# Query block of w_in as f32 on the hardware queues, with the first five x tiles

**Trace summary.** The page is one execution under the profiler, slowest core; times in us unless marked ns, Lnnn a source line. Parts: engine busy times, 40 slices in busy tenths (PEclk is TensorE's granted clock), DMA queues, the critical chain, the costliest instruction groups (busy, mean ns, idle before and its releaser), DMA issues.

```text
span 823.9 us, 13693 instructions; the slowest of 8 cores (818.4 to 823.9 us)
## 1 busy us (share of the span) xinstructions
PE 799.1 (97%) x4441; PEld 402.7 (49%) x4441; DVE 371.6 (45%) x704; ACT 205.2 (25%) x443; POOL 176.1 (21%) x294
## 2 busy tenths in 40 slices
PE   6999999999999899999999999999999999999996
PEld 2455554444444444444555554444444465564653
DVE  1637888878975576332322322323322422322323
ACT  4174343334323321221001011011211211211212
POOL 3744335256424243201010000000000100000001
PEclk9999999999999999999999999999999999999998
DMA  9999867776769699996997985640500220400302
GB/s 203 169 210 199 200 157 216 217 165 186 214 129 128 174 192 184 177 227 125 234 173 184 194 171 149 121 154 26 178 1 1 81 99 1 150 5 27 128 1 78
DMA packets 98230, 115.94 MB, mean 141 GB/s; under 512 B 44529, under 2 KB 73329, under 8 KB 98162
## 3 DMA queue, kind: packets, MB, share of 16 engines
q1 hardware_dynamic: 59330, 73.11, 33.5%
q0 software_dynamic: 33648, 27.79, 25.0%
q10 hardware_dynamic: 5184, 14.16, 4.6%
HBM read 95.84 MB, written 35.72 MB: 160 GB/s over the span
## 4 chain that ended last, share of the span: by engine, by line
PE 83%; DMA 6%; DVE 5%; issue 3%; ACT 1%; SPq 1%; POOL 1%; DVEq 0%; POOLq 0%; ACTq 0%
PE pb L492 60%; PE pb L672 20%; DMA qkT<-qk_tok 2%; DMA w_in<-w_in 2%; DMA h_s<-hb 1%; DVE Ccp L874 1%; PE pT L509 1%; DMA identf<-ident 1%; PE pb L500 1%; DVE Ccp L871 1%; DVE u L949 1%; SPq L1268 1%; DVE oT L865 0%; DVE bnst L850 0%; PE pb L526 0%
## 5 line engine op out<-in xcount | busy, mean ns | idle before, releaser
L492 PE MATMUL pb<-h2T,gu 128*128 128x384 bf16 (+1 forms) x1760 | 326.2, 347 | 2.0 <-ACT sgg L809 2.0
L492 PEld LDWEIGHTS pb<-h2T,gu 128*128 128x128 bf16 x1760 | 172.1, 98 | 154.0 <-issue 2.5
L1029 DVE TENSOR_TENSOR aT<-pb,sgg 128x384 bf16<-128x384 f32 (+1 forms) x110 | 67.2, 611 | 234.6 <-PE pb L492 229.4
L809 ACT ACTIVATE sgg<-pb 128x384 bf16<-128x384 f32 (+1 forms) x110 | 58.6, 533 | 306.9 <-PE pb L492 299.6
L492 PE MATMUL pb<-h1T,w_in 128*128 128x512 bf16 x512 | 117.8, 380 | 1.2 <-ACT Ccp L756 0.7
L672 PE MATMUL pb<-wdnB,aT 128*128 128x512 bf16 (+1 forms) x490 | 103.6, 373 | 0.0
L1093 POOL TENSOR_SCALAR ms<-ss 128x1 f32<-128x1 f32 x50 | 13.0, 260 | 390.3 <-ACT junk L685 389.5
L1037 DVE TENSOR_TENSOR xr<-pb,xr 128x512 f32<-128x512 f32 (+1 forms) x69 | 47.2, 684 | 105.5 <-PE pb L672 105.5
L492 PE MATMUL pb<-w_in,h1T 128*128 128x512 bf16 x336 | 77.4, 379 | 2.1 <-DVE oT L967 1.4
L492 PEld LDWEIGHTS pb<-h1T,w_in 128*128 128x128 bf16 x512 | 48.9, 98 | 56.1 <-issue 2.9
L672 PEld LDWEIGHTS pb<-wdnB,aT 128*128 128x128 bf16 x490 | 48.0, 98 | 54.7
(11 more groups left out here) (123 smaller groups left out, 589.4 us busy)
## 6 DMA issues: line engine op xcount, KB each, us to landing
xr<-x_s SPq DMA_DIRECT2D x34, 512.0 KB, 6.8
xr<-x SPq DMA_DIRECT2D x18, 512.0 KB, 5.6
x_s<-xr ACTq DMA_DIRECT2D x17, 512.0 KB, 5.8
x_s<-xr SPq DMA_DIRECT2D x17, 512.0 KB, 3.6
y<-xr SPq DMA_DIRECT2D x16, 512.0 KB, 3.2
xin<-x SPq DMA_DIRECT2D x13, 512.0 KB, 5.6
gu<-w_gate POOLq DMA_DIRECT2D x11, 512.0 KB, 10.0
gu<-w_up POOLq DMA_DIRECT2D x11, 512.0 KB, 13.5
```

The lines of the kernel that those rows point to most:

```text
L492: ins = pe.matmul(bk[:, 0:N], lhsT=lhsT, rhs=rhs, start=(i == 0), stop=(i == len(chunks) - 1))
L809: act.activation(out=sgg[n % 2][:, 0:N], in_=bk[:, 0:N], func=AF.Silu).then_inc(free_sem(("f", g, fc, 0)), 1)
L1029: dve.tensor_tensor(out=aT[:, a_slot(g, fc), 0:N], in0=bk[:, 0:N], in1=sgg[FO[g, fc] % 2][:, 0:N], op=ALU.mult).then_inc(free_sem(("f", g, ...
```

**Old kernel.**

| | before |
|---|---|
| time, median of 3 runs | 825.08 us (823.52 to 826.16) |
| profiled execution, its own time | 825.51 us |
| its span, slowest core | 823.9 us |
| spans of the 8 cores | 818.4 to 823.9 us |
| PE, PEld busy | 799.1 us (97%), 402.7 us |
| DVE, ACT, POOL busy | 371.6, 205.2, 176.1 us |
| PE busy from 0 to 10, 10 to 20, 20 to 30, 30 to 40 us | 5.47, 8.33, 8.94, 9.02 us |
| PE busy from 40 to 60 us | 20.00 us |

**Computes.**

```python
def layer(x, conv_state, ret_state, pos0, norm1_g, w_in, conv_w, ret_gn_g, w_out,
          norm2_g, w_gate, w_up, w_down):
    h = rmsnorm(x, norm1_g)
    proj = h @ w_in                     # (.., 1024) @ (1024, 3584)
    q, k, v, g, bg, cg, xt = jnp.split(proj, splits, axis=-1)   # 7 blocks of 512
    qh = rotary(q.reshape(B, L, RET_HEADS, RET_HD), pos)
    kh = rotary(k.reshape(B, L, RET_HEADS, RET_HD), pos) * (RET_HD ** -0.5)
    ...
    o, R_new = retention_chunkwise(qh, kh, vh, ret_state.astype(jnp.float32))
    ...
    o_ret = (jax.nn.silu(g.astype(jnp.float32)) * o).astype(x.dtype)
    u = cg * xt
    ...
    o_conv = bg * conv_y
    x = x + jnp.concatenate([o_ret, o_conv.astype(x.dtype)], axis=-1) @ w_out
    h2 = rmsnorm(x, norm2_g)
    x = x + (jax.nn.silu(h2 @ w_gate) * (h2 @ w_up)) @ w_down
    return x, conv_new, R_new
```

**Change tried.** The query block is loaded as four f32 pieces of 512 KB (raw) on SyncE's and ScalarE's queues, between the x tiles 0 to 4, in the order of one list for each queue; each of these x tiles is split in column halves over the two queues. raw lies in the buffers of the rotation and the convolution, which are not yet in use. A new word c casts a piece to bf16 on VectorE. LOADS begins with the key block. The first group's words are in another order, and of the last M and H words some stand later, one pair in the first FFN passes.

```diff
@@ -43,17 +43,22 @@
 BQ, BK, BV, BG, BB, BC, BX = range(7)
 CONV_BLK = (BC, BX, BB)
 HALF = {"q": BQ, "k": BK}
-LOADS = ((BQ, 0, 4), 3, (BQ, 4, 8), 4, (BK, 0, 4), (BK, 4, 8), (BV, 0, 8), (BG, 0, 8), (BC, 0, 8), (BX, 0, 8), (BB, 0, 8))
-FIRST = ("K0*4 w0*7 Y0 X0 K0 Y0*2 X0 P0 w0*3 s0 q0 X0 K0 P0 s0*2 q0 K0 Y0 P0 s0*2 q0 X0 K0 s0*2 Q0*2 P0 Q0 X4 K0 Y4 Q0 s0*2 "
-         "k0*3 Q0 P4 Q0*2 K0*3 Q4*2 R0.00 Q0*3 R0.01 Q4 R0.02 R0.10 Z4 X1 G0*2 X1 Y1 R0.11 R0.03 Q0*2 P1 R0.12 C0*3 G0 R0.20 "
-         "X1 Y1 G0 R0.04 R0.21 C0 R0.13 Y1 P1 C0 R0.22 Q1 R0.30 C0 R0.31 G4 C0 R0.14 X1 C0 J4 C0 K0 R0.23 C0 R0.32 R0.33 "
-         "P1 C0 R0.24 C0 Q1 X2 Q1 S4 Y1 C4 Q1*2 R0.34 R1.00 Y2 S4 C4 Y2 Q1 G1 ")
+CAST_DVE = (0,1,2,3,)
+CAME = dict.fromkeys(range(7), 16)
+CAME[BQ] = 2
+SP_FIRST = "x0a id x1a q0 x2a q2 cs x3a x4a"
+ACT_FIRST = "x0b x1b q1 x2b q3 x3b x4b"
+LOADS = ((BK, 0, 4), (BK, 4, 8), (BV, 0, 8), (BG, 0, 8), (BC, 0, 8), (BX, 0, 8), (BB, 0, 8))
+FIRST = ("w0 X0 w0 Y0 w0*4 X0 P0 c0 w0 s0*2 X0 P0 s0*2 c0 Y0*2 K0 X0 c0 K0 s0*3 c0 q0 s0 P0 q0 Y0 K0 s0 Q0*2 X4 q0 P0 Q0 "
+         "K0 s0 Y4 k0*2 Q0 P4 k0 Q0*3 Q4 R0.00 Q0*2 K0 R0.01 Q4*2 X1 K0 Q0 R0.02 K0*2 Z4 R0.10 G0*2 X1 Q0 Y1 R0.11 "
+         "R0.03 P1 Q0 R0.12 C0 X1 Y1 C0*2 R0.20 G0*2 R0.04 C0 R0.21 P1 Y1 C0 K0 R0.13 Q1 R0.22 R0.30 C0 R0.31 X1 J4 G4 C0 "
+         "R0.14 C0*3 R0.23 R0.32 R0.33 P1 C0 R0.24 C0 Q1 X2 Q1 S4 Y1 C4 Q1*2 R0.34 R1.00 Y2 S4 C4 Y2 Q1 G1 ")
 SECOND = ("X2 R1.01 P2 G1 B0*2 P2 G1 N0 R1.02 N0 B0 C4 R1.10 P1 B0 M0 S4 J4 R1.03 J4 Q1 R1.11 M0 X2 G1 H0 S4 R1.12 X2 "
           "R1.04 C1 R1.20 Y2 R1.13 B0*2 H0 P2 Q1 C1 R1.14 Q1*2 B0 N0 Q1 N0 R1.21 B0 P3 R1.30 S4 P3 R1.22 C1 Y2 R1.23 C1 P3 "
           "M0 P2 J4 X3 C1*2 Q2 Q1 C1 S4 R1.31 M0 R1.24 H0 C1*2 R1.32 C1 R1.33 Q2 Y3 Q2 X3 C1*2 R2.00 Q2 R1.34 Q2 J4 G2 H0 "
@@ -64,8 +69,8 @@
 LAST = ("R3.02 B2*2 A1 V4 Q3 R3.10 P3 M2 B2 Q3*2 S4 B2 R3.11 R3.03 M2 R3.20 B2 N2 H2 R3.12 C3 B2 R3.04 B2 N2 B2 M2 H2 C3 "
         "Q3 R3.21 N2 R3.13 B4 H2 Q3 M2 R3.22 R3.14 C3 A2 C3 Q3 R3.30 L0 C3*2 R3.23 B4 R3.31 H2 C3 N4 C3 R3.32 L0 M4 "
         "R3.33 C3 L0 C3 F0 R3.24 C3 F0 C3 R3.34 F0*2 H4 F0 N3 F0 B3 W0 B3*2 F0 W0 F0 M3 N3 ")
-DRAIN = ("N3 B3 H3 B3 F0 B3 A3 F0 H3 V3 M3*2 H3 F0*2 B3*2 N3 F0*3 H3 M3 F0 ")
-FIRST_PASS = ("F1*4 A4 F1*2 I0*4 F1*2 L0 F1*8 L0 D0*8 T0*4 F2*2 L0 F2*4 I1*4 F2*6 L0 F2*4 D1*8 L0 T1*4 F3*6 I2*3 F3*4 L0 F3*6 "
+DRAIN = ("N3 B3 H3 B3 F0 B3 A3 F0 V3 M3 F0 H3 F0 B3*2 N3 M3 F0*2 H3 F0*2 ")
+FIRST_PASS = ("F1 M3 F1 H3 F1*2 A4 F1*2 I0*4 F1*2 L0 F1*8 L0 D0*8 T0*4 F2*2 L0 F2*4 I1*4 F2*6 L0 F2*4 D1*8 L0 T1*4 F3*6 I2*3 F3*4 L0 F3*6 "
               "D2*6 L0 T2*3 F4*6 I3*3 W1 F4*10 D3*6 T3*3 F5*6 I4*3 W1 F5*10 D4*6 T4*3 ")
 
 
@@ -318,9 +323,11 @@
             h1T.append(sb(mix, "h1T1", [8, 512], BF16))
             cs = sb(mix, "cs_sb", [NT, 2, 64])
             tab = sb(mix, "tab_sb", [sum(TABLE.values())])
-            ra = [sb(mix, "ra%d" % i, [512]) for i in range(2)]
-            rm = [sb(mix, "rm%d" % i, [512]) for i in range(2)]
-            Ccp = [sb(mix, "Ccp%d" % i, [512]) for i in range(4)]
+            rot = sb(mix, "rot", [4, 512])
+            ra, rm = [rot[:, i, :] for i in (0, 2)], [rot[:, i, :] for i in (1, 3)]
+            Cc = sb(mix, "Cc", [4, 512])
+            Ccp = [Cc[:, i, :] for i in range(4)]
+            raw = [Cc[:, 0:2, :], Cc[:, 2:4, :], rot[:, 0:2, :], rot[:, 2:4, :]]
             u = sb(mix, "u", [2 + 512])
             oT = sb(mix, "oT", [8, 512], BF16)
             qk_tok = sb(mix, "qk_tok", [5, 2, 512], BF16)
@@ -371,6 +378,8 @@
         id_in, g1_in, g2_in, gf_in, tab_in = sem("id_in"), sem("g1_in"), sem("g2_in"), sem("gf_in"), sem("tab_in")
         w_in_in = [sem("w_in_in%d" % i) for i in range(7)]
         half_in = [sem("half_in%d" % i) for i in (BQ, BK)]
+        raw_in = [sem("raw_in%d" % i) for i in range(4)]
+        x_half = [sem("x_half%d" % i) for i in range(5)]
         w_out_in = sem("w_out_in")
         gu_in = [sem("gu_in%d" % j) for j in range(NGU)]
         wdn_in = [sem("wdn_in%d" % i) for i in range(4)]
@@ -430,6 +439,25 @@
 
         def turned_out(e, key):
             e.wait_ge(pt_free, TP[key] + 1)
+        def load_first(e, words):
+            for word in words.split():
+                if word[0] == "q":
+                    i = int(word[1])
+                    e.dma_start(out=raw[i].rearrange("p c n -> p (c n)"), in_=w_in_d[BQ, i]).then_inc(raw_in[i], 16)
+                    continue
+                if word == "id":
+                    e.dma_start(out=identf[:, :], in_=ident_d).then_inc(id_in, 16)
+                    continue
+                if word == "cs":
+                    e.dma_start(out=cs[:, 0:4, :, :], in_=cs_d[:, 0:4, :, :]).then_inc(cs_in[0], 16)
+                    continue
+                i = int(word[1])
+                dst, arrived, _ = x_buf(i)
+                part = {"": slice(0, D), "a": slice(0, 512), "b": slice(512, D)}[word[2:]]
+                rows = slice(BY_X[i] * 128, (BY_X[i] + 1) * 128)
+                e.dma_start(out=dst[:, part], in_=x_d[rows, part]).then_inc(x_half[i] if word[2:] == "b" else arrived, 16)
 
         def h1(g):
             return h1s if g == 4 else h1T[g % 2]
@@ -530,7 +558,7 @@
                     pe.matmul(pS[:, :, :], lhsT=identb[:, :], rhs=h1T[0][:, 0:4, cols(0)], start=True, stop=True)
                 elif stage in HALF:
                     blk, t = HALF[stage], T[k]
-                    pe.wait_ge(half_in[blk], 16)
+                    pe.wait_ge(half_in[blk], CAME[blk])
                     h1_in_place(pe, t)
                     bk, _ = bank_for(("q", t, blk))
                     for kc in range(4):
@@ -540,8 +568,8 @@
                     blk, s = qstep(g, k)
                     t = T[s]
                     if blk in (BQ, BK):
-                        pe.wait_ge(half_in[blk], 16)
-                    pe.wait_ge(w_in_in[blk], 16)
+                        pe.wait_ge(half_in[blk], CAME[blk])
+                    pe.wait_ge(w_in_in[blk], CAME[blk])
                     h1_in_place(pe, t)
                     if (t, blk) in begun:
                         n = BANK["q", t, blk]
@@ -685,7 +713,7 @@
                 act.activation(out=junk[:, :], in_=src, func=AF.Square, scale=1.0 / 32.0,
                                accum_out=ss[:, c:c + 1]).then_inc(sq_done[kind], 1)
 
-            act.dma_start(out=x_buf(1)[0], in_=x_d[BY_X[1] * 128:(BY_X[1] + 1) * 128, :]).then_inc(x_buf(1)[1], 16)
+            load_first(act, ACT_FIRST)
             act.wait_ge(pool_own, 1)
             act.activation(out=junk[:, 0:4], in_=mhalf[:, :], func=AF.Silu).then_inc(warm, 1)
             prior.append((warm, 1))
@@ -717,11 +745,17 @@
                     i = XO[T[k]]
                     src, arrived, count = x_buf(i)
                     act.wait_ge(arrived, count)
+                    if "x%db" % i in ACT_FIRST:
+                        act.wait_ge(x_half[i], 16)
                     square(0, i, T[k], src)
                     if i == 0:
                         for half, bk in enumerate((pS, pO)):
                             act.wait_ge(g1_full, half + 1)
                             act.activation(out=g1b[:, half * 512:(half + 1) * 512], in_=bk[:, :, :], func=AF.Copy).then_inc(g1_done, 1)
+                elif stage == "c" and k not in CAST_DVE:
+                    act.wait_ge(raw_in[k], 16)
+                    act.activation(out=w_in[BQ][:, 2 * k:2 * k + 2, :], in_=raw[k][:, :, :], func=AF.Copy
+                                   ).then_inc((half_in if k < 2 else w_in_in)[BQ], 1)
                 elif stage == "P" and T[k] in BY_PE:
                     t = T[k]
                     turned(act, ("x", t))
@@ -890,6 +924,10 @@
                         h1_in_place(dve, BY_X[i - 1])
                     dve.scalar_tensor_tensor(out=hb0[:, :], in0=x_buf(i)[0], scalar=rstd[:, t:t + 1], in1=g1b[:, :],
                                              op0=ALU.mult, op1=ALU.mult).then_inc(hb0_done, 1)
+                elif stage == "c" and k in CAST_DVE:
+                    dve.wait_ge(raw_in[k], 16)
+                    dve.tensor_copy(out=w_in[BQ][:, 2 * k:2 * k + 2, :], in_=raw[k][:, :, :]
+                                    ).then_inc((half_in if k < 2 else w_in_in)[BQ], 1)
                 elif stage == "Z":
                     dve.wait_ge(sc_in, 16)
                     dve.wait_ge(tab_in, 16)
@@ -1221,11 +1259,9 @@
                     sp.wait_ge(hb0_done, i + 1)
                     if T[k] not in BY_PE:
                         sp.dma_start_transpose(out=h1(g)[:, :, cols(T[k])], in_=hb0[:, :]).then_inc(h1_in, 16)
-                    if i == 0:
-                        load_cs(0)
-                    elif i == 1:
+                    if i == 1:
                         load_cs(2)
-                        sp.wait_ge(w_in_in[BQ], 16)
+                        sp.wait_ge(w_in_in[BQ], CAME[BQ])
                         sp.dma_start(out=tab[:, :], in_=tab_d).then_inc(tab_in, 16)
```

(4 more changed lines are left out.)

**Predicted.** TensorE was taken as busy nearly throughout except at the head, where the stream of bytes sets the pace. 825.1 less 2.5 (key block) less 0.3 (normalisations), 0.3 given back (gate block): 822.6 us, between 818.5 and 826.5.

**Outcome.** About level: a run takes 0.25% more time than it did.

| | before | after |
|---|---|---|
| time, median of 20 runs each | 824.15 us | 825.99 us |
| ratio, with its 95% interval | | 1.0025 (1.0014 to 1.0036) |
| profiled execution, its own time and span | 825.51, 823.9 us | 823.31, 821.4 us |
| mean span of all cores in the timed runs | 820.4 us | 820.4 us |
| mean span of the slowest core in the timed runs | 823.1 us | 824.3 us |

The account below looks back on a forecast made before the run.

Parts of the forecast that it names:

- The x tiles come sooner: In the head: the fourth and fifth normalisations, at 21.55 and 29.75 us before, should start 3 to 8 us sooner.
- the key block whole at 27 to 30 us: In the head: with less ahead in its queue, w_in's key block lands sooner, gaining 1 to 4 us, most likely 2.5.
- four casts in VectorE's idle time: In the head: four casts of query pieces, below 1.28 us each, fall into VectorE's idle time.
- the gate block may take back some: After the key block: the gate block, first used at 45.94 us from full engines, may give back 0.3 us.
- the moved normalisations are off TensorE's path: Last normalisations, some moved into the first FFN passes: off TensorE's path, gaining 0 to 0.5 us, 0.3 in the sum.
- The way to the other side: In the head: f32 loads delay x3, key and value blocks issue behind it, TensorE starts 2.5 us later, 827.6 us; slower 0.17.

**Why the prediction was wrong.**

The forecast was 822.6 us, faster by 0.3%, within 818.5 to 826.5. The measured 826.0 us lies in the range, but the kernel became slower (ratio 1.0025, interval 1.0014 to 1.0036). The forecast was the sum of 2.5 us won at the key block, 0.3 us won by the moved normalisations and 0.3 us lost at the gate block. The first term had the wrong sign: the head became 1.9 us longer. That this error and the normalisations, taken at a small part of their worth, nearly cancel and leave the time within the range is luck.

**The main cause.** The new arrangement of the head's loads, the five x tiles split over both hardware queues, brings the tiles that are needed first later. Two kernels that differ in the loads of the head alone, both with the changed lists and both with the query block cast by GpSimd, took 0.9984 of the time before with the old arrangement (0.9968 to 1.0000) and 1.0030 with the new one (1.0010 to 1.0050): 0.46%, 3.8 us, on two chips, each against its own runs of before. In the traces the third normalised tile starts at 18.8 instead of 16.1 us, the fourth at 23.8 instead of 18.7, and the first matmul on w_out at 107.1 instead of 103.9 us. The f32 query block itself adds nothing that can be measured: with it the kernel took 1.0025, with the cast by GpSimd 1.0030. The moved normalisations paid most of this back: alone they took the time to 0.9968 (0.9952 to 0.9983). The tiles' arrival, and not TensorE's clock, makes the head long: with eight more matmuls without use, most cores had the full clock from 12.4 to 13.9 us on, and the third tile still started at 19.2 us and the first matmul on w_out at 107.0.

**Step: "The x tiles come sooner", by 3 to 8 us for the fourth and fifth.** This is the step that failed. They started at 24.18 and 30.80 us on the slowest core, where the kernel before had 21.55 and 29.75; in the median of the eight cores they came 1.7 and 0.3 us later, and the third 3.0. I took "earlier in a list, on a faster queue" for "there earlier". The DMA engines were at least 92% busy from 3 to 20 us either way, and with everything issued in the first 7 us the five tiles, four query pieces and a table share them; the old arrangement kept x3 and x4 behind query halves in GpSimd's queue, and so out of the way of x1 and x2. The Trainium skill, page "DMA: Bandwidth & Descriptors", section "Queues, rings and completion order", says that each DMA engine goes round between the queues that have work for it, a packet at a time. That would make a tile slower with every byte that the other queues hold; the measured arrivals agree, but no run here isolates it, and it is an explanation, not a finding. Which part of the arrangement costs most, the split into half rows, x3 and x4 on the hardware queues, or the early table, was not separated either.

**Step: the key block whole at 27 to 30 us, which gives 1 to 4 us.** This was the largest term of the sum, and it failed too. The block had less in front of it in its own queue, but it is issued only behind the third and fourth x tile, its second half at 23.2 to 24.0 us instead of 15.1 to 16.9. It was whole at 30.7 to 32.7 us, where the kernel before had 29.7 to 31.0. TensorE's wait for the second half, the link of 15.19 us in the chain before, did go: in the trace after, the matmuls that need it start at 33.96 us on the slowest core with no wait for it; for the first half that core waited 1.15 us, until 28.76 us. But TensorE came to them late itself, since the chain now ran through the x tiles. A wait that disappears because its owner arrives later is no gain. The late issue also left a hole, with the engines 11 to 34% busy from 20 to 22 us on three cores. Filling it by issuing the key block first was no cure: the time rose to 1.0092.

**Step: four casts in VectorE's idle time.** Right in the price (two took 1.29 us), and wrong in the place: two stood directly ahead of the second tile's normalisation in the chain. It did not matter for the time: normalising the second tile ahead of them brought that tile 1.1 us sooner in the median, and the kernel took 1.0036.

**Step: the gate block may take back some.** It did not: its first matmul had no wait for a weight on any core. The slowest core waited 1.1 us for a block of w_in at 70.7 us.

**Step: the moved normalisations are off TensorE's path, 0 to 0.5 us.** Mis-sized: the sum had 0.3 us for them, and moved alone they gave 2.6. They were on the path through ScalarE's order: a store of a normalised tile, itself waiting for VectorE, stood ahead of a silu, and the silu held a bank. The kernel before had 2.0 to 3.5 us of TensorE's idle time there on each core, and none of it was left after the move. I had not looked at that stretch, though the page's largest group names 2.0 us of idle time behind this silu.

**The way to the other side.** I named x3 landing later and 827.6 us. The direction and the size fit the outcome; the mechanism given, that the key and value blocks are issued late behind it, does not, as the kernel with the new list and the old loads issues the key block at 14.89 us on one core, where the kernel before did so at 8.6 to 11.3 us on its cores, and its head is 1.5 us shorter than before (first matmul on w_out at 103.9 instead of 105.5 us).

**What the forecast had no term for: the slowest of eight.** The mean core is unchanged, 820.4 us before and after, and the slowest is 1.2 us longer. Eight more matmuls without use in TensorE's idle time at 13 to 17 us brought the kernel from 1.0025 to 0.9991 although they moved the typical core's first gate matmul by only 0.3 us: they shortened the slowest core by 2.5 us and the mean core by 0.8. In one execution of the changed kernel no core had TensorE's full clock for good before 20.3 to 23.5 us (a granted clock of 0.50, or matmuls at the half pace), and with the eight matmuls only one core ran so past 13.9 us. Whether the slow cores come from that clock stays open: the 25 cores of the timed runs with a mean clock of 0.993 took 820.4 us, no more than the mean core. In the traces of four kernels, the one before among them, the slowest core is one that waited 2.65 to 3.7 us for a transposing DMA in the middle of the kernel.

**What to carry to other kernels.**

Where the DMA engines are full, putting loads earlier or on another queue only decides which tile waits: keep what is needed later out of the queues until the first tiles are in, and predict each tile's arrival, not the sum. Read the wait of the limiting engine also where it is two steps away: a store issued by an in-order engine can hold up the next copy out of PSUM, and with it the matmuls. Where the metric is the slowest core, look at the mean and the slowest core apart: here eight matmuls without use in a gap of the head took 2.5 us off the slowest and 0.8 off the mean. And check a granted clock of 1.00 at the start of a trace against the pace of the matmuls themselves.

**What the runs showed of the hardware.**

TensorE's first matmuls of 128x512 bf16 came 0.43 us apart on all cores of before and after, and 0.22 apart once the full clock was granted: at 11.1 to 15.5 us on the eight cores of before, but for good only at 20.3 to 23.5 us after, where waits for normalised tiles add up to 1.9 to 4.2 us from 9 to 33 us (0.5 to 1.1 before). Five of those eight cores had the full clock for 3.4 us in between and lost it for 3.4 or 6.8 us; three had it first at 21.1 to 22.0 us, while the view prints 1.00 for them from the start. VectorE copied 128x1024 from f32 to bf16 in 0.69 us, about half the 1.28 us of its normalisation of the same size. And 2 MB of weights issued at 2 us instead of at 18 to 24 moved the third x tile from 19.3 to 23.8 us and the end by 0.67%: the mean span of the cores rose by 6.3 us, as much as the first matmul on w_out came later (6.2 us), so the order of arrival at the head goes straight through to the end of an 825 us kernel.
